# Pairing the picks of the second context tile with the start of the latent mixer

### What does this kernel compute?

```python
# peer, for a tile of 128 tokens
s1 = jnp.einsum('thd,hkd->thk', qh[:, :, 0], sub_k1); s2 = ...
v1, i1 = lax.top_k(s1, 16); v2, i2 = lax.top_k(s2, 16)
cand = (v1[..., :, None] + v2[..., None, :]).reshape(128, 8, 256)
sc, pos = lax.top_k(cand, 16)
eid = jnp.take_along_axis(cid, pos, axis=-1)
g = jax.nn.softmax(sc, axis=-1)
act = jax.nn.gelu(jnp.einsum('thed,td->the', u_tab[eid], xb))
out = jnp.einsum('the,thed->td', g * act, v_tab[eid])
# mixer of layer 0, the latent stream
hl = modulate(x, sh1l, sc1l)
a_val, a_gate, q, k, v = jnp.split(hl @ w_in + b_in, cuts, axis=-1)
u = depthwise_conv(a_val * jax.nn.sigmoid(a_gate), conv_w, conv_b)
```

### What was edited?

The picks of tile 1 leave their own 40 slots. In the latent mixer's list each of the eight pick stages is followed by one of the eight first stages: norms (`xs`, `xn`), gates and values. This list is spread over 190 slots in place of 150. The convolution's pieces each come one place earlier against the projections and heads. The values' input `cin` and the sigmoid of the gates `sg` get places at the front of the arena that the picks don't use; `u1`, the convolution's sum of the latents, now shares `sg`'s place, and `ut` shares `cin`'s.

```diff
@@ -100,10 +100,11 @@
         rope = [(name, 0, t) for t in (2 * s, 2 * s + 1) for name in ("ropes", "rope")]
         heads = [[(f"sc{i}", 0, s), (f"av{i}", 0, s)] for i in range(4)]
         if s == 1:
-            o = ready + [qs[0]] + pieces[0] + [qs[1]] + pieces[1] + [qs[2]] + rope
+            chosen = picks(1)
+            o = [st for pair in zip(chosen, ready) for st in pair] + pieces[0] + [qs[0]] + pieces[1] + [qs[1]] + pieces[2] + [qs[2]] + rope
             for c in range(4):
-                o += [heads[c][0], pieces[2 + c][0], heads[c][1], pieces[2 + c][1]]
-            o += pieces[6] + pieces[7]
+                o += [heads[c][0], pieces[3 + c][0], heads[c][1], pieces[3 + c][1]]
+            o += pieces[7]
         else:
 
             mods = [mod_pairs(0, ks) for ks in ((4, 5), (6, 7), (8,), (9, 10), (11,))]
@@ -143,10 +144,11 @@
 
         gathers(4)
         spread(router(l, s)[8:] + picks(t)[4:], 40)
-        spread(picks(t + 1), 40)
+        if (l, s) != (0, 0):
+            spread(picks(t + 1), 40)
 
     first_gathers(0, 0, 0)
-    spread(mixer0(1) + picks(2)[:4], 2 * E - 84 - 22)
+    spread(mixer0(1) + picks(2)[:4], 2 * E - 44 - 22)
     gathers(22)
     first_gathers(0, 1, 2)
     spread([st for k in range(MODS) for st in [("msum", 1, k - 1)] * (k > 0) + [("mod", 1, k)]] + [("msum", 1, MODS - 1)] + norm("x", 1, 0)
@@ -374,17 +376,17 @@
         bms = (ring_all[0:2, 0:6 * D], arena[0:2, 0:6 * D])
 
         sg = cut(1024).rearrange("p (c n) -> p c n", c=CC)
-        ut = sg.rearrange("p c n -> p (c n)").rearrange("p (t n) -> p t n", t=NS)
-        u1 = cut(1024).rearrange("p (c n) -> p c n", c=CC)
-
-        us = (ring_all[:, 8 * D:9 * D].rearrange("p (c n) -> p c n", c=CC), u1)
+        cin_ = cut(CC * CW + 8)
+        cin = cin_[:, 0:CC * CW].rearrange("p (c n) -> p c n", c=CC)
+        ut = cin_[:, 0:NS * 512].rearrange("p (t n) -> p t n", t=NS)
+
+        us = (ring_all[:, 8 * D:9 * D].rearrange("p (c n) -> p c n", c=CC), sg)
         pr0_ = cut(2048)
         probs = pr0_.rearrange("p (c n) -> p c n", c=4)
         qk = pr0_[:, 0:NS * QKW].rearrange("p (t n) -> p t n", t=NS)
         pt_ = cut(2048)
         pt = pt_.rearrange("p (c n) -> p c n", c=4)
         tmp1, tmp2 = pt_[:, 0:QKW], pt_[:, QKW:2 * QKW]
-        cin = cut(CC * CW).rearrange("p (c n) -> p c n", c=CC)
         qt = cut(1024).rearrange("p (c n) -> p c n", c=4)
         assert at <= AREA - 1408
         qkvb, qkg = arena[:, AREA - 1408:AREA - 640], arena[:, AREA - 640:AREA]
```

### What did one profiled run look like?

One profiled execution on the slowest core, in us unless ns is written; L12 is line 12 of the kernel. 1 busy time (PEld: TensorE's weight loads), 2 busy tenths in 40 slices (PEclk: granted clock), 3 DMA queues, 4 the chain that ended last, 5 costly groups with the idle time before them and its releaser, 6 DMA issues.

```text
span 2888.1 us, 26622 instructions
## 1 busy us (share of the span) xinstructions
PE 2243.1 (78%) x6928; PEld 1161.7 (40%) x6928; DVE 1704.3 (59%) x4313; ACT 952.0 (33%) x2754; POOL 1005.7 (35%) x772
## 2 busy tenths in 40 slices
PE   5765597788688887887888789968855977878886
PEld 3524453355234453443322244436643633222222
DVE  1654569846676657679544454444446698455555
ACT  1111134442454334344333333322101344333333
POOL 0000134433233334444434334510001444666664
PEclk7767799899899899999999999979877999999999
DMA  6344399989788989999999999942333999999997
GB/s 237 144 161 153 122 425 409 416 338 350 269 316 352 362 308 384 408 413 405 422 427 426 427 418 425 425 198 85 117 109 143 405 385 415 423 427 427 428 427 328
DMA packets 137170, 957.29 MB, mean 331 GB/s; under 512 B 17097, under 2 KB 17609, under 8 KB 23249
## 3 DMA queue, kind: packets, MB, share of 16 engines
q0 software_dynamic: 110592, 805.36, 68.0%
q1 hardware_dynamic: 26464, 150.61, 13.9%
HBM read 954.76 MB, written 1.15 MB: 331 GB/s over the span
## 4 chain that ended last, share of the span: by engine, by line
PE 24%; DMA 16%; DVE 14%; issue 5%; POOL 5%; ACT 3%; POOLq 0%; DVEq 0%; ACTq 0%; SPq 0%
DMA ring<-in_uv,rows_idx 16%; PE expert_sum L854 12%; PE bank L723 11%; POOL ring L699 5%; DVE ring L1465 4%; ACT diag L1041 1%; DVE stats L1150 1%; DVE arena L1436 1%; PE bank L731 1%; DVE arena L1439 1%; DVE arena L1441 1%; ACT wexp L1038 1%; ACT L952 0%; DMA rows<-mod_d 0%; ACT gel L1036 0%
## 5 line engine op out<-in xcount | busy, mean ns | idle before, releaser
L854 PE MATMUL expert_sum<-ring,diag 128*128 128x512 f32 x3072 | 1498.2, 632 | 441.5 <-ACT diag L1041 425.5
L699 POOL DMA_INDIRECT ring<-in_uv,rows_idx x768 | 1005.5, 1309 | 1853.8 <-PE expert_sum L854 801.1
L1465 DVE CUSTOM_DVE_ANT_0 ring<-ring,h 128x1024 f32<-128x1024 f32 x768 | 924.4, 1223 | 582.9 <-DMA ring<-in_uv,rows_idx 573.6
L854 PEld LDWEIGHTS expert_sum<-ring,diag 128*128 128x128 f32 x3072 | 576.1, 198 | 1324.9 <-ACT diag L1041 716.1
L1036 ACT ACTIVATE gel<-dots 128x1 f32<-128x1 f32 x768 | 154.3, 201 | 1118.8 <-DVE dots L1465 1118.1
L1041 ACT ACTIVATE diag<-con,wexp 128x128 f32<-128x128 f32 x768 | 308.3, 401 | 25.1
L723 PE MATMUL bank<-ht,w 128*128 128x256 f32 x1216 | 277.0, 388 | 4.2 <-issue 1.9
L723 PEld LDWEIGHTS bank<-ht,w 128*128 128x128 f32 x1216 | 236.2, 195 | 48.3 <-issue 16.2
L1038 ACT ACTIVATE wexp<-gel,gates 128x1 f32<-128x1 f32 x768 | 226.1, 294 | 43.0
L723 PE MATMUL bank<-w,ht 128*128 128x256 f32 x960 | 212.7, 382 | 2.6 <-ACT ht L1015 1.5
L723 PEld LDWEIGHTS bank<-w,ht 128*128 128x128 f32 x960 | 184.0, 192 | 34.6 <-issue 9.9
(11 more groups left out here) (153 smaller groups left out, 1291.0 us busy)
## 6 DMA issues: line engine op xcount, KB each, us to landing
w<-in_w_mod SPq DMA_DIRECT2D x48, 1024.0 KB, 8.7
w<-in_w_q SPq DMA_DIRECT2D x24, 1024.0 KB, 4.9
w<-in_ml_w_in SPq DMA_DIRECT2D x18, 1024.0 KB, 5.5
w<-in_ab_w_in SPq DMA_DIRECT2D x14, 1024.0 KB, 5.5
ring<-in_uv,rows_idx POOLq DMA_INDIRECT x768, 11.9
w<-in_ab_w_out SPq DMA_DIRECT2D x8, 1024.0 KB, 6.5
rows<-mod_d SPq DMA_DIRECT2D x14, 512.0 KB, 6.0
w<-in_ml_w_out SPq DMA_DIRECT2D x4, 1024.0 KB, 4.9
```

The source lines that it names most:

```text
L699: pool.indirect_dma_start(out=ring[:, j % RING, :], out_offset=None, in_=a[f"uv{l}"][:, :], in_offset=bass.IndirectOffsetOnAxis(ap=rows_id ...
L854: mm = pe.matmul(expert_sum[:, c * 512:(c + 1) * 512], diag[:, j % NDIAG, :], ring[:, j, D + c * 512:D + (c + 1) * 512], start=(first and ...
L1465: dve.tensor_tensor_reduce(out=r, in0=r, in1=h[:, t, :], scale=1.0, scalar=0.0, op0=ALU.mult, op1=ALU.add, accum_out=dots[:, b:b + 1]).the ...
```

### What were the times without the change?

| what | before |
|---|---|
| median of 3 runs | 2893.83 us (2893.05 to 2899.84) |
| profiled execution | 2889.99 us |
| its span | 2888.1 us |
| TensorE matmul busy | 2243.1 us (78%) |
| VectorE busy | 1704.3 us (59%) |
| ScalarE busy | 952.0 us (33%) |
| read from HBM | 954.76 MB, 331 GB/s over the span |
| gathered expert rows (software queue) | 805.36 MB |

### Did it help?

Change in run time: -0.65%.

The changed kernel takes 2874.08 us (median of 6 runs, 2867.72 to 2879.14); the kernel before, run beside it, 2892.49 us (6 runs). The ratio is 0.9935, 95% interval [0.9921, 0.9949]: 18.4 us faster.

A forecast was written before the change was run, and what follows sets the result against it. The expert passes were taken to set the end, with TensorE, VectorE and transfers close together in the paired stretch. Saving 33 us there and giving back some 23 left about 10, so 2883 us, between 2862 and 2900.

The forecast's parts named there:

- the picks were full and the mixer behind them badly overlapped: Second tile's picks: transfers 401 to 421 GB/s, VectorE busy 37 to 38 of 40 us; mixer at 600-640 us: VectorE 13.5, 296 GB/s.
- every engine was close to its limit in the picks: While the second context tile's picks run, all engines were said to be nearly full, with transfers at 401 to 421 GB/s.
- the pairing takes idle time out: Picks paired with norms, gates and values: no work removed, but about 42 slots take 125 us, 33 less than before.
- The term that was mis-sized: Norms, gates and values behind the picks, with about 18 slots: put at 60 us in the kernel before.
- The picks' 40 slots: Second context tile's picks in the kernel before: put at about 98 us for their 40 slots.
- the paired stretch: Picks with norms, gates and values, about 42 slots: TensorE 72 + 28 us, VectorE 51 plus some 50, transfers about 115; taken as 125.
- The slots moved into the later mixer: 16 slots moved into the later mixer cost 1.2 to 1.72 us each there, some 23 us given back.
- The net forecast: Over the first two expert passes, about 10 us stay saved, nearly all on the path.
- The way to the slower side: VectorE waits in order for ScalarE's roots and TensorE's banks between picks; paired stretch 150 us, time about 2909 us; slower: chance 0.17.

### Why was the prediction right, and where it was too small?

The main cause, as measured: pairing VectorE's pick stages with the norms, gates and values, whose projections are TensorE's, lets the two engines work at the same time. The stretch meant here runs from expert slot 44, where the picks of tile 1 begin, to the latents' last value stage. With the same stages and slots but the picks ahead of the norms, gates and values, the kernel took 2890.84 us, a ratio of 0.9999 to the kernel before; with the pairing and all but two of the slots left in the stretch it took 2870.43 us, 0.9923. It shows in the transfers: over the stretch they moved 378 GB/s before (DMA share 0.95), and 409 (1.00) with 56 of the 58 slots paired.

- That the picks were full and the mixer behind them badly overlapped: right for VectorE and the transfers. Before, VectorE was busy 83.5 of 96.6 us in the picks, at 408 GB/s, then 31.9 of 73.4 us in the norms, gates and values. That every engine was close to its limit in the picks was a misreading: TensorE was busy 74.6 of the 96.6 us and ScalarE 46.5, and the change uses this room. Of the two windows read for it, the one from 440 to 480 us lies ahead of these picks, which begin at 482.3.
- That the pairing takes idle time out: right, and the waits show which. The list of waits over the stretch in the kernel before has TensorE's expert sums waiting for ScalarE's diagonals, and VectorE waiting for the projections of the values (line 1235) and for ScalarE's roots (engine and line, what it waited for: us in total, times, longest):

```profile
PE expert_sum L854 <- ACT diag L1041: 30.3, 9, 6.5
DVE arena L1235 <- PE bank L723: 28.7, 4, 17.5
...
DVE rstd L1143 <- ACT std L952: 6.3, 2, 3.7
```

The changed kernel, with picks for VectorE ahead of each such wait, shows the first two at little more than half and none of the third; the reciprocals behind the roots have no idle time ahead of them (last column of their row on VectorE's lines, 0.0):

```profile
PE expert_sum L856 <- ACT diag L1043: 17.8, 8, 4.6
...
DVE arena L1237 <- PE bank L725: 15.7, 4, 7.1
```

```profile
L1145 DVE RECIPROCAL rstd<-std 128x1 f32<-128x1 f32 x2 | 0.3, 156 | 0.0
```

and the kernel with the same slots but unpaired has all three back:

```profile
PE expert_sum L856 <- ACT diag L1043: 33.1, 11, 6.5
DVE arena L1237 <- PE bank L725: 28.3, 4, 17.2
...
DVE rstd L1145 <- ACT std L954: 9.4, 2, 6.8
```

The diagonals follow VectorE's dot products, and these queue behind whatever stands ahead of them on VectorE. Of the 30.3 us, 22.0 lie in the picks, where VectorE is busy 86% of the time, and 8.4 in the norms, gates and values, where it waits itself; unpaired it is 21.2 and 11.9 us.

- The term that was mis-sized: the time that norms, gates and values with their 18 slots took before. It was put at 60 us, from no row, and measured 73.4 us. The picks' 40 slots, put at 98 us, took 96.6; the paired stretch, put at 125 us, took 129.8. So the stretch saved 40.2 us where 33 were forecast. The 125 was itself in part a guess, 10 us above the largest of its terms (transfers, 115), and it came near by some luck: in the 129.8 us no engine was full, with TensorE busy 109.8 us where 100 were summed, VectorE 94.7 where 101 were, and a DMA share of 0.92.
- The slots moved into the later mixer, put at 23 us for 16 (1.2 to 1.72 us each), cost 21.6 us for 17, or 1.27 us each: right, but only roughly. Kernels with the same order of the convolution give 1.0 us a slot with the old order (542.4 us paired against 525.2 before) and 1.6 with the new (546.8 against 519.9 unmoved), in one trace of each. With the pairing spread over 58 slots, which moved only two, the later part took 525.1 us, as before, and the kernel was no slower than the changed one. The moved slots were therefore no source of gain.
- The net forecast, 10 us, was too small by these sizes: 40.2 - 21.6 = 18.6 us, against 18.4 us of the medians. The way to the slower side, a paired stretch of 150 us by waits between picks, did not come: it took 129.8 us, and VectorE waited less, not more.
- The convolution's new order and the arena's places were given no term. With the convolution's old order and the pairing the kernel took 2866.58 us, so the gain doesn't come from that order. Order and places without the pairing brought 4.6 us; order, places and moved slots without it, nothing (the 2890.84 us above).

The Trainium skill, "Perfetto Trace Analysis", section "Optimization Strategy" under "Identifying Performance Opportunities", says of kernels whose most contended engine changes over time that "performance may be improved by interleaving those regimes". The traces agree: picks (VectorE 86% busy) and norms, gates and values (TensorE 87%) took 170.0 us in turn and 148.9 us interleaved, with 58 and 56 slots.

### What carries over to other kernels?

Where two neighbouring stretches are full on different engines, interleave their stages; spreading them thinner in the same order only moves slots, and those are paid for later (here 26.3 us were saved in the stretch and 22.7 paid behind it, and the kernel's ratio was 0.9999). The gain ends where something else is full: here the transfers, at 409 GB/s. To judge such a change, count a recurring instruction in both traces and compare the stretches between equal counts; two spans of one execution each can hide a good part of the difference (here they showed 10.8 us of 18.6) in stretches where no stage moved. And size both stretches before by their own windows: here the guess for the second was 13 us short, which was more than the whole net forecast.

### What did the runs show that was not expected?

The way to slot 44, where all six kernels run the same stages, took between 481.8 and 488.0 us in their profiled executions, and the way from slot 256 to the end between 1710.6 and 1715.3 us. So two single spans can differ by some microseconds in stretches where no stage moved, a good part of an effect of 18 us. What makes them vary was not looked into. The kernel with the pairing and the convolution's old order was the fastest of all, 2866.58 us, 3.5 us shorter than the changed kernel up to the last value and 4.4 us shorter from there to slot 256, in one trace of each; whether the old order is the better one with the pairing stays open.
